# Prefix-context MLA + S5 layer on eight cores: the order of the S5 table work on VectorE around the key/value tiles

## What was changed

Three things change, and what is needed for them.

1. The C table of block 0 is made right after the `mod2` panels, in the place where VectorE waited for the end of the u projection and then made the B table of block 2. For that the `ust` buffers lie at 145 KB (and `qsb` at 151), the C tables use `btmp` and no `dtmp`, `CT` is loaded ahead of the ninth `mod2` panel, and the wait for the `ust` writes stands ahead of ScalarE's key copies and of VectorE's `rotation_angles(1)`.
2. In the twelve rounds the first six still make the C table of block 1; the last six now make the B table of block 2.
3. The key rope stands ahead of the query statistics.

```diff
-        ust = [at(f"ust{i}", 67.25 + 2 * i, [P, SSM]) for i in range(3)]
+        ust = [at(f"ust{i}", 145 + 2 * i, [P, SSM]) for i in range(3)]
-        dtmp = at("dtmp", 108.5, [P, PB * 9 * GC])
-        qsb = at("qsb", 154, [ROWS, H, QK])
+        qsb = at("qsb", 151, [ROWS, H, QK])
@@ SP
-                if n == N_OF["cq"][0]:
+                if n == N_OF["mod2"][8]:
                     sp.dma_start(CT[:, :, :, :, :], a["c_states"]).then_inc(cst_in, 16)
@@ ScalarE, ahead of the key copies
+            for i in range(3):
+                act.wait_ge(u_out[i], 16 * (NT // 3))
@@ VectorE: bp_half(b, d, r) becomes bp_part(b, i), i = 0 to 11, one instruction each
+                if i == 0:
+                    ch(tt(o_, bi if r else br, lr, ALU.mult))
+                elif i == 1:
+                    ch.step(tt(t1, br if r else bi, li, ALU.mult))
+                elif r == 0:
+                    ch.step(tt(o_, o_, t1, ALU.add))
+                else:
+                    tt(o_, o_, t1, ALU.subtract).then_inc(bpD_ready, 1)
                     V_.wait_ge(bpD_ready, 2 * b + d + 1)
@@ after the mod2 panels
-            V_.wait_ge(kv_done, LAT_TILES + U_TILES)
-            for d in range(2):
-                for r in range(2):
-                    bp_half(2, d, r)
+            V_.wait_ge(cst_in, 16)
+            for i in range(12):
+                cp_part(0, i)
+                ch.wait()
@@ the twelve rounds
-                if t == UKV_TILES // 2:
-                    for i in range(3):
-                        V_.wait_ge(u_out[i], 16 * (NT // 3))
                 for i in (2 * t, 2 * t + 1):
                     ch.wait()
-                    cp_part(1 if i < 12 else 0, i % 12)
+                    cp_part(1, i) if i < 12 else bp_part(2, i - 12)
@@ behind the key norms
-            for p in range(2):
-                V_.wait_ge(uq_sq, p + 1)
-                V_.tensor_reduce(own_st[:, 8 + 4 * p:12 + 4 * p], ...)
-            ...
-            rsqrt(qst[:, 0, :], own_st[:, 8:16], qst[:, 1, :], last=qst_ready)
             ch(tt(krg[:, :, :], kr[:, :, :], kg[:, None, NOPE:].to_broadcast([P, NT, ROPE]), ALU.mult))
             ch.step(tt(ks, rk, r_k, ALU.mult))
...
             ch(tt(r1, tk[:, 0], tk[:, 1], ALU.subtract))
             ch.step(tt(r2, tk[:, 2], tk[:, 3], ALU.add))
+            for p in range(2):
+                V_.wait_ge(uq_sq, p + 1)
+                V_.tensor_reduce(own_st[:, 8 + 4 * p:12 + 4 * p], ...)
+            ...
+            rsqrt(qst[:, 0, :], own_st[:, 8:16], qst[:, 1, :], last=qst_ready)
             ch(tt(kn, kn, ks[:, :, :, None].to_broadcast(shn), ALU.mult))
...
+            for i in range(3):
+                V_.wait_ge(u_out[i], 16 * (NT // 3))
             used(V_, last_of(RING_MID, N_LATE))
             used(V_, last_of(RING_MID + 1, N_LATE))
             rotation_angles(1)
```

More of the change, by code:

```diff
@@ L1170, in _, with bp_part @@
                 ch.step(stt_(im_, im_, -1.0, bbt[:, 1], ALU.mult, ALU.subtract))
-            def bp_half(b, d, r):
+            def bp_part(b, i):
+                d, r, i = i // 6, i // 3 % 2, i % 3
                 pr, sh = slice(PB * b, PB * b + PB), [P, PB, 8, GC]
@@ L1179, in bp_half @@
                 t1 = btmp[:, 0:512].rearrange("p (m q c) -> p m q c", m=PB, c=GC)
[L1180 to L1184, removed]
-                    V_.wait_ge(bpD_ready, 2 * b + d + 1)
-                else:
-                    ch.step(ins)
-            for d in range(2):
-                for r in range(2):
-                    bp_half(0, d, r)
+                if i == 0:
[6 more added lines that the diff above has]
+                    tt(o_, o_, t1, ALU.subtract).then_inc(bpD_ready, 1)
+                    V_.wait_ge(bpD_ready, 2 * b + d + 1)
+            for i in range(12):
+                bp_part(0, i)
             V_.wait_ge(mod1_T, MOD1_PE)
@@ L1215, in _ @@
                 if 2 <= q < 6:
-                    bp_half(1, q // 2 - 1, q % 2)
+                    for i in range(3):
+                        bp_part(1, 3 * (q - 2) + i)
                 if q == 12:
@@ L1224, in _ @@
             stt_(gain2[:, :], modb[:, 32:40, 0], 1.0, VEC[:, V_N2:V_N2 + 8], ALU.add, ALU.mult).then_inc(gain2_ready, 1)
-            V_.wait_ge(kv_done, LAT_TILES + U_TILES)
-            for d in range(2):
-                for r in range(2):
-                    bp_half(2, d, r)
-            V_.wait_ge(cq_sq, 2)
-            ch.step(tt(own_st[:, 3:4], own_st[:, 1:2], own_st[:, 2:3], ALU.add))
-            ch.step(ts(own_st[:, 3:4], own_st[:, 3:4], 1.0 / QL, EPS))
-            rsqrt(own_st[:, 4:5], own_st[:, 3:4], own_st[:, 5:6])
-            V_.wait_ge(cq_read, 2)
-            ts(cqs[:, :], cqs[:, :], own_st[:, 4:5]).then_inc(cqn_ready, 1)
             def cp_part(b, i):
@@ L1246, in cp_part @@
                 re, im = (CP_[b][:, r, d].rearrange("p m (q c) -> p m q c", c=GC) for r in range(2))
-                t1 = dtmp[:, :].rearrange("p (m q c) -> p m q c", m=PB, c=GC)
+                t1 = btmp[:, :].rearrange("p (m q c) -> p m q c", m=PB, c=GC)
                 out_, x_, y_, op = ((re, cr, lr, ALU.mult), (t1, ci, li, ALU.mult), (re, re, t1, ALU.subtract),
@@ L1252, in cp_part @@
                     ins.then_inc(cpD_ready, 1)
-                    V_.wait_ge(cpD_ready, (2, 1, 3)[b])
+                    V_.wait_ge(cpD_ready, b + 1)
                 else:
@@ L1257, in _ @@
             V_.wait_ge(cst_in, 16)
+            for i in range(12):
+                cp_part(0, i)
+                ch.wait()
+            V_.wait_ge(cq_sq, 2)
+            ch.step(tt(own_st[:, 3:4], own_st[:, 1:2], own_st[:, 2:3], ALU.add))
+            ch.step(ts(own_st[:, 3:4], own_st[:, 3:4], 1.0 / QL, EPS))
+            rsqrt(own_st[:, 4:5], own_st[:, 3:4], own_st[:, 5:6])
+            V_.wait_ge(cq_read, 2)
+            ts(cqs[:, :], cqs[:, :], own_st[:, 4:5]).then_inc(cqn_ready, 1)
             for t in range(UKV_TILES):
@@ L1308, in _ @@
             ch.step(tt(r2, tk[:, 2], tk[:, 3], ALU.add))
+            for p in range(2):
+                V_.wait_ge(uq_sq, p + 1)
+                V_.tensor_reduce(own_st[:, 8 + 4 * p:12 + 4 * p], sqq[p][:, :].rearrange("p (h d) -> p h d", h=4),
+                                 AX.X, ALU.add).then_inc(sq_used, 1)
+            V_.wait_ge(sq_used, UKV_TILES + 2)
+            ch.step(ts(own_st[:, 8:16], own_st[:, 8:16], 1.0 / QK, EPS))
+            rsqrt(qst[:, 0, :], own_st[:, 8:16], qst[:, 1, :], last=qst_ready)
             ch(tt(kn, kn, ks[:, :, :, None].to_broadcast(shn), ALU.mult))
@@ L1784, in kernels_of_chunks @@
                 if b < NB - 1:
-                    pe.wait_ge(cpD_ready, (2, 2, 3)[b])
+                    pe.wait_ge(cpD_ready, b + 1)
                 else:
```

## The program it belongs to

```python
mod = silu(c) @ w_mod + b_mod                       # six vectors of 1024; a second set for the context
h, hc = modulate(rmsnorm(x), sh1, sc1), modulate(rmsnorm(ctx), csh1, csc1)
cq, ckv, kr, u, gl = split(h @ w_in)                # 384, 256, 32, 512, 2048 columns
q = rope(rmsnorm(rmsnorm(cq) @ w_uq))               # 8 heads of 64 + 32
k, v = mla_kv(ckv, kr)                              # k = rmsnorm([k_nope, kr]), its last 32 turned by rope
a = softmax(q k^T / sqrt(96)) v @ w_o_attn          # keys: 512 latent + 256 context tokens
x_f, x_b = scans of bu over all tokens              # S5: 32 groups, 64 complex states, 16 channels each
s = glu(gelu(u * d_skip + Re(C x_f) + Re(C x_b)))
x = x + g1 * ((sigmoid(ga) * a + sigmoid(gs) * s) @ w_out)
x = x + g2 * ((silu(gate) * val) @ w_down)          # val, gate = dwconv3(h2 @ w_up)
```

## Baseline

| what | before |
|---|---|
| median of 3 runs | 435.49 us (434.73 to 435.89) |
| the profiled execution | 434.32 us, span of its slowest core 432.5 us |
| spans of the cores | 429.8 to 432.5 us |
| PE busy | 366.1 us, 85% of the span |
| VectorE busy | 298.7 us, 69% |
| ScalarE busy | 182.3 us, 42% |
| POOL busy | 55.1 us, 13% |
| the chain that ended last | PE 41%, VectorE 12%, ScalarE 3%, issue 3% |

### Its profile

How to read it: one execution, slowest core, us unless ns; L and a number is a source line. 1 busy time by engine, 2 the same in 40 slices (tenths; PEclk the granted TensorE clock), 3 DMA queues, 4 the chain that set the end, 5 groups by cost and what they waited for, 6 DMA issues and landing times.

```text
span 432.5 us, 6662 instructions; the slowest of 8 cores (429.8 to 432.5 us)
## 1 busy us (share of the span) xinstructions
PE 366.1 (85%) x2491; PEld 243.1 (56%) x2491; DVE 298.7 (69%) x706; ACT 182.3 (42%) x388; POOL 55.1 (13%) x54
## 2 busy tenths in 40 slices
PE   4038789999999999806987899599897999999995
PEld 1027467554464466505567788453475788888731
DVE  6869498988369999995665869992335566666411
ACT  3466190430115531634565864123232756666310
POOL 1100000000000008699800001001000000000000
PEclk9999879999999999956999999899996999999999
DMA  7999999899974194200500366699999999999500
GB/s 201 319 344 282 341 330 329 266 289 313 314 244 189 30 320 152 84 0 3 144 1 3 73 158 161 204 313 333 346 345 341 339 343 324 303 323 350 175 0 26
DMA packets 22836, 96.81 MB, mean 224 GB/s; under 512 B 3569, under 2 KB 9553, under 8 KB 12820
## 3 DMA queue, kind: packets, MB, share of 16 engines
q1 hardware_dynamic: 21860, 94.68, 68.4%
q10 hardware_dynamic: 944, 1.70, 1.0%
HBM read 94.05 MB, written 2.33 MB: 223 GB/s over the span
## 4 chain that ended last, share of the span: by engine, by line
PE 41%; DVE 12%; ACT 3%; issue 3%; DVEq 0%; ACTq 0%
PE ps L1532 24%; PE ps L1920 4%; DVE CP L1017 3%; PE ps L1710 2%; PE ps L1901 2%; PE ps L1760 2%; PE ps L1701 1%; DVE dtmp L1017 1%; PE ps L1819 1%; DVE W L1412 1%; DVE W L1017 1%; PE ps L1846 1%; PE ps L1719 1%; PE ps L1779 1%; PE ps L1805 1%
## 5 line engine op out<-in xcount | busy, mean ns | idle before, releaser
L1025 DVE SCALAR_TENSOR_TENSOR cv<-ps,VEC,cv 128x64 f32<-128x64 f32 x88 | 23.0, 282 | 33.7 <-ACT cv L988 32.1
L1532 PE MATMUL ps<-ring,h2T 128*67 128x256 f32 x176 | 43.4, 391 | 0.3 <-DVE ring_lo L475 0.3
L1143 DVE SCALAR_TENSOR_TENSOR ring<-ring,c_row 128x1024 f32<-128x1024 f32 x32 | 38.8, 1224 | 6.0 <-DMA ring<-in_panels 5.3
L1532 PE MATMUL ps<-ring,xnT 128*128 128x512 f32 x96 | 41.5, 592 | 0.0
L1532 PE MATMUL ps<-ring,hoT 128*66 128x256 f32 (+1 forms) x160 | 33.2, 368 | 0.0
L1532 PE MATMUL ps<-up_hi,h2T_hi 128*67 128x256 f32 x88 | 29.4, 334 | 2.9 <-DVE ring_lo L475 2.9
L1532 PEld LDWEIGHTS ps<-ring,xnT 128*128 128x128 f32 x96 | 18.2, 190 | 22.1 <-issue 22.0
L1532 PEld LDWEIGHTS ps<-ring,h2T 128*67 128x67 f32 x176 | 23.6, 144 | 11.3 <-issue 1.1
L1532 PEld LDWEIGHTS ps<-ring,hoT 128*66 128x66 f32 x160 | 22.0, 138 | 11.5 <-issue 0.5
L475 DVE TENSOR_TENSOR ring_lo<-ring,up_hi 128x1024 fp32r<-128x1024 f32 x22 | 26.6, 1218 | 0.0
L1630 PE MATMUL ps<-kvw,xnT 128*128 128x288 f32 x96 | 25.1, 426 | 1.6 <-DVE xnT L1022 1.6
(11 more groups left out here) (275 smaller groups left out, 773.4 us busy)
## 6 DMA issues: line engine op xcount, KB each, us to landing
ring<-in_panels SPq DMA_DIRECT2D x78, 1024.0 KB, 18.2
xall<-in_x SPq DMA_DIRECT2D x1, 2048.0 KB, 14.3
TTm<-kf_scratch SPq DMA_DIRECT2D x32, 64.0 KB, 2.3
u_scratch<-ust ACTq DMA_DIRECT2D x6, 256.0 KB, 9.4
ring<-in_panels SPq DMA_DIRECT2D x2, 768.0 KB, 13.2
ustage<-u_scratch SPq DMA_DIRECT2D x8, 192.0 KB, 3.7
ring<-in_panels SPq DMA_DIRECT2D x2, 576.0 KB, 10.1
xall<-in_ctx SPq DMA_DIRECT2D x1, 1024.0 KB, 19.4
```

The lines of the kernel that those rows point to most:

```text
L1025: return V_.scalar_tensor_tensor(out=o_, in0=x_, scalar=s, in1=y_, op0=op0, op1=op1)
L1143: ins = V_.scalar_tensor_tensor(out=w[:, i, :] if last else vjunk[:, :], in0=w[:, i, :], scalar=1.0, in1=c_[:, :], op0=ALU.mult, op1=ALU.m ...
L1532: ins = pe.matmul(out_, w_, x_, start=(first and i == 0), stop=(last and i == len(wx) - 1))
```

## On the chip

Faster: a run takes 1.6% less time than it did.

The changed kernel takes 428.79 us (median of 5, 427.25 to 442.35; of the kernel before 435.04, 434.05 to 435.89). The ratio of the two kernels is 0.9843 [0.9816, 0.9869], 6.8 us faster. Predicted were 6.5 us and 429.0. (The ratio compares means, 428.23 and 435.04 us, and leaves out two runs of the changed kernel, 442.14 and 442.35 us, in which the cores of one die showed a lower clock.) The execution profiled took 428.65 us, 426.8 of it span on core 2, its slowest. That is 5.67 us less than the profiled execution of the kernel before (434.32).

A forecast was written before the change was run, and what follows sets the result against it. PE's gap was held to be bound by VectorE's end of block 2's C table: 2.95 us earlier, 3.7 more parts ahead of POOL's start, each saving 1.75, gain 6.5: 435.49 to 429.0 us, range 427 to 431.5.

The forecast's parts named there:

- The B parts in the rounds: Block 2's B parts in the last six rounds: 10.4 us instead of 10.85, a gain of 0.45 us.
- P: What POOL's q work costs VectorE ahead of POOL's table: 4.45 us, as before, with bounds 0.9 and 7.4.
- full exclusion: VectorE beside POOL's q work: each POOL instruction holds VectorE for its whole duration, 7.4 us in all.
- Six cheap parts, six dear ones: Block 2's C table: six parts at 0.79 us ahead of POOL's table start at 180.55, six at 1.75 behind it.
- That correction: 0.7 us taken off the six dear C parts, as the same reckoning gave 197.6 for the kernel before, measured 196.89.
- X: Time when VectorE is through with block 2's C table: 196.89 before, 190.35 forecast, a gain of 6.5 us.
- The delay by the early CT load: CT's 0.5 MB ahead of eight mod2 panels makes them 1.7 us later, so C of block 0 ends at 125.3.
- The wait for 128.6: VectorE, after C of block 0, waits for the squares of cq, ready at 128.6; this covers CT's delay.
- Rival 4: Mod2 panels behind CT come a whole landing late, up to 13.1 us: some 7 us slower, 442.5; chance 0.05.
- rival 1: POOL's q work costs VectorE only about 1 us: X 182.5, gain 14, 421.5 us; chance 0.08.
- rival 2: VectorE always goes first and POOL's q comes late, PE turning it at 187.5: gain 8, 427.5 us; chance 0.11.
- rival 3: POOL's q work costs VectorE 7.4 us, 2.2 parts precede 180.55: gain 0 to 1.5, 434.7 us; chance 0.08.

The follow-up runs named there:

- 423 us version: The changed kernel with one more wait: POOL's tables of block 3 wait until VectorE has ended the C table of block 2; 423.16 us, ratio 0.9742.
- first four experiments: Kernel before with only the rope moved, 435.06 us; changed kernel with rope back, 427.87, with CT loaded late, 428.77, with POOL's tables behind C of block 2, 423.16.

## Looking back

### Why the prediction was right, and where it wasn't

**The place and the chain of argument held, with small misses.** The first reduction fell at 131.21 (131.3 predicted), the rounds ended at 153.01 (152.8), the rope took 1.57 us (1.7), the large key product began at 161.71 (161.6). C of block 0 left 9.81 us of idle time standing, because the squares of cq were the later limit, which is why the rounds gained 2.6 us and not 8.9. The B parts in the rounds gave less than the forecast had: the last six rounds took 10.96 us instead of 11.12, 0.16 less and not 0.45. So VectorE's lead at the end of the rounds was 2.74 us, not 2.95.

**P, the price of POOL's q work, was 4.26 us for 4.45.** Taking P "as before" over the two ends was right, and the runs with the rope put back, and with the wait, bear it out: the price stays near the same wherever the work meets VectorE (13.10 and 13.37 us to the first C part; a gap of 10.23 and 10.41). But the sequence that the prediction told failed. It had POOL's first product between the two key products; it stood behind both. The three large products fell on the three angles, none on the keys.

The Trainium skill, page "SBUF — State Buffer", section "SBUF: two separate sides", says this of a VectorE instruction in a two-port mode, or with two SBUF inputs against a GpSimd one that reads SBUF: whichever engine starts first holds the shared port pair for the whole instruction, and the other blocks fully. The trace agrees on who blocks whom: in the kernel before the C part at 180.35 was ahead of POOL's first table product and paid nothing, while POOL took 1.64 us instead of 1.21. The one-input angle is held up too (2.45 us instead of 1.09), but no row names its mode. What VectorE loses is less than a whole POOL instruction: a C part goes from 0.79 to 1.77 us beside POOL's 1.21. This doesn't refute the rule. From start to start and without a wait a C part takes 0.67 us (134.90 to 135.57 in the kernel before) and a POOL product 1.17 (185.75 to 186.92 in the 423 us version); one behind the other that is 1.84, near the 1.77 of the pair. So what the prediction called full exclusion, each POOL instruction added whole to VectorE's time, priced it too high.

**Six cheap parts, six dear ones.** The first part came at 174.81, 1.0 us earlier than predicted, since only 3.31 of P were paid by then, and the rest made six parts cost 0.93 instead of 0.79. The count of six came out. The six dear ones took 10.60 us, 1.77 each; the prediction took 9.8, having subtracted 0.7 us by which its reckoning overshot for the kernel before. That correction is the term that was mis-sized, and the rows say why. In the kernel before, POOL's table started at 180.55 in the middle of a part (180.35 to 181.15), and that part kept its cheap price: three whole parts were cheap, not 2.25, which is worth 0.75 x 0.96 = 0.7 us. In the changed kernel POOL started at 180.43 and the seventh part at 180.51, just behind it, so nothing was saved. X is 191.11, not 190.35. With q's turning 0.12 us earlier on this core, the gain by the lag is 5.66 us, not 6.5.

**By the ratio the time moved by 6.8 us, 1.2 more than the lag.** The two profiled executions differ by the lag alone, 5.67 us, and the interval of the ratio is 1.15 us to each side, so the rest is hardly clear of the noise. That 6.8 lies nearer to the forecast's 6.5 than 5.66 does is luck as far as these runs show: the mechanism was right in the main, and its size was 5.7. A part of the rest may be real. PE's clock falls for some microseconds near 325 us (before: near 331) on all cores of before and on four of the eight after. Windows of PE in the changed kernel, core 2 and core 0:

```profile
325.00:330.00 5.00, 5.00 (x21) 0.59 1.00 328
325.00:330.00 5.00, 5.00 (x35) 1.00 1.00 344
```

Core 0 needs 231.4 us from the key transposes to its end, core 2 234.4. But the slowest core sets the time, and it has the stretch in both. Nor is the start of q's turning quite the same on all cores, 180.6 us before and 179.3 after in the mean of eight, from one execution each in which the cores differ by about 3 us. In the three other profiles that contain the new order of tables, on the chip of the first four experiments, that mean is 178.3 to 179.0; with the rope alone, on that chip too, the gates end at 180.0. This speaks for an earlier end of the gates by about 1 us, which the forecast took as unmoved, but no run isolates it.

**The delay by the early CT load failed too**, without an effect: 1.7 us were predicted for the last mod2 panels, none was seen, and CT landed in 11.0 us. C of block 0 was done at 118.8 instead of 125.3, with 9.8 us to spare instead of 3.3. The wait for 128.6 would have covered the delay. Rival 4 needed eight.

**The rivals.** POOL's work was not nearly free (rival 1): the run without it shows 3.31 us by the first part alone. POOL starved in one product only, 6.09 us (rival 2): q was ready at 179.85, just ahead of the gates' end. How near that was shows in the run of the rope alone, where q came 1.66 us late: it is VectorE's 2.7 us of lead at the end of the rounds that keeps q off the path in the changed kernel. Full exclusion as rival 3 reckoned it would have made P 7.4.

### What to carry to other kernels

When two engines slow each other, look for what can simply wait: a single wait that holds a table nobody needs yet gave 5.85 us of lag (4.7 to 4.8 us of time) on top of the changed kernel, as much lag as the whole rearrangement of this change (5.66). To move such work to other neighbours moves its price and doesn't lower it. And ask at which clock of the bounding engine a gap exists at all: the same wait, in the kernel before, was worth nothing on the chips where PE came later by itself.

### What the runs showed of the hardware

- Instructions issued back to back can keep the other engine out for a whole row of them: a POOL product stood 6.09 us behind two key products, and a wait between the two let it in (4.42 us). A C part stood 3.66 us behind three POOL instructions. It isn't so each time: in the changed kernel the C part at 180.51, held by POOL's first table product (180.43), was through at 182.28, ahead of POOL's second (181.62 to 183.36), though no wait stands between those two. What decides it no run shows.
- A POOL instruction of 1.21 us alone costs a VectorE part of 0.79 us some 0.98, and POOL loses about 0.5 (1.74 instead of 1.21).
- A shorter gap didn't spare PE its clock. Windows of PE in the 423 us version:

```profile
186.00:188.00 2.00, 1.14 (x6) 0.50 0.00 0
190.00:192.00 2.00, 2.00 (x12) 0.50 0.00 0
```

Behind 4.39 us of standing the clock is at 0.50, the lower of its two levels (1.2 of 2.4 GHz), and the 36 transposes take 6.76 us; behind 10.23 us they took 5.98, and behind 0.27 us, on the chip at 0.81, 4.93. Behind 0.71 us they took 4.39, in the kernel with a wait between the key products (core 5), where the clock over them was 1.00:

```profile
191.73 4.39 PE L1702 MATMUL ps<-ident,ksb 128*96 128x128 f32 x36 [0.71 <-ACT kT L818]
```

By these rows the gap of 10.23 us cost 1.6 us beyond its length and the one of 4.39 us 2.4: shortening it gave none of that back.
